# Where a unit's column-quarter products stand: spread over the unit, or all at its end

## The chip, the core and the metric

The kernel runs on one core of a Trainium2 chip. The metric is the device time of one execution in microseconds (us), the median over several runs; a separate execution was recorded by the hardware profiler, and all rows below come from it. PE is TensorE (PEld its weight loads), DVE is VectorE, ACT is ScalarE, POOL is GpSimd, SP is SyncE, whose queue issues the loads.

## The reference

One inference step of a two-layer decoder. Layer 0 is a gated linear recurrence; layer 1 is a stick-breaking attention block. It handles one new sequence of 512 positions (the prompt) and eight running sequences with 4 new tokens each (the samples, 32 rows in all), each of which has 1024 earlier positions in a paged cache. What matters here is the attention of the samples over the cached pages:

```python
z = jnp.einsum('bqkgd,bskd->bkgqs', qb, k).astype(jnp.float32) / math.sqrt(HEAD_DIM)
z = z + bias.astype(jnp.float32)[None, :, :, None, None]
log_keep = jnp.where(mask, jax.nn.log_sigmoid(-z), 0.0)
suffix = lax.cumsum(log_keep, axis=4, reverse=True) - log_keep
attn = jnp.where(mask, jnp.exp(jax.nn.log_sigmoid(z) + suffix), 0.0)
o = jnp.einsum('bkgqs,bskd->bqkgd', attn.astype(v.dtype), v)
```

There are 16 query heads in 4 groups of key heads, a head has 128 columns, and a page has 128 positions. The output is multiplied with a gate and a last matrix; the query and gate projections are large matrix products over the 544 rows of prompt and samples together.

## The kernel before, in words

All large products are in three passes of float32 parts: a weight tile is split by ACT into a high part and by DVE into the rest, and PE multiplies high by high, high by low and low by high. A *unit* is 8 weight tiles of 128x128; each tile meets the 544 rows in two halves of 272 columns, so a unit is 8 x 2 x 3 = 48 products (`unit`, L799 to L801 in `three_pass`). Before a unit's first tile, before each tile `c` and after the last (`c == UT`, 8) the function `at_tile` places other work of PE between the products.

The last seventeen units of the projections of layer 1 (`n` from 63 to 79) carry the samples' attention; call them page units 0 to 16, `j = n - PAGES_AT`. Page unit `j` takes one cached page of four sequences for the keys of step `j`, and finishes the values of step `j - 2`:

- `key_turn(j, i)` (L1133) transposes key block `i` (4 transposes) from the page buffer `KPG[j % 2]` into the one PSUM tile `KT`; ACT (blocks 0 and 2, L1680) or DVE (blocks 1 and 3, L2294) copies it to one of the four places of `KPT`.
- `scores(j, i)` (L1143) multiplies the queries with a key block; its output goes to 32 of the 128 PSUM partitions for each of the four key heads: a product on a *column quarter*. A call has 4 products; each shows as 2 instructions.
- `weights_turn(j)` (L1151) transposes attention weights, `values(j)` (L1167, `weigh`) multiplies them with the value pages in `VPG`, on column quarters too, 16 products that show as 32 instructions. `new_values` does so for the samples' own new tokens.
- DVE's `logits(j)` (L2334) needs all four score blocks; then ACT (`keep_logs`), DVE (`run_sums`) and ACT (`weight_exp`, L1702) make the weights of the step, which PE turns two units later.
- After the values of steps 0 to 7, ACT's `sums_copy(0)` (L1714) empties the PSUM tile `OS`; in ACT's order it stands in page unit 9, ahead of `weight_exp(8)`, a copy of weights (L1710), a sigmoid with its two table loads, and the first key copy of unit 10.

The loads of this stage all stand in SP's one queue, in program order: for page unit `j` the four value pages of step `j - 1`, then the four key pages of step `j + 2`, then the weights of the unit three ahead. There is one buffer `VPG` and two buffers `KPG`, and so the queue waits:

```python
sp.wait_ge(kp_t, 4 * (j - 1))          # load_keys: the buffer's last key_turn
sp.wait_ge(d_pv, event(j - 1) + 1)     # load_values: the values before are done
if 1 <= j - 1 < NHALF:
    load_values(j - 1)
if 2 <= j + 2 < NHALF:
    load_keys(j + 2)
if n + 3 < D_UNITS:
    load_d(n + 3)
```

Each page has its own address, which SP reads from a table (L559) before it issues the transfer (L560). `key_turn(j, 0)`, the first work of unit `j`, waits for all four key pages of step `j`.

After page unit 16 come the last turns and values, the split of the gated output (`y2_split`, `y2_rest`, L2351), and the output projection.

Of the kernel before, what the change touches and what calls it, by code (L numbers as in the profile page):

```python
# [53 lines left out]
UT = 8  # L54
# [58 lines left out]
NHALF = 2 * NPAGE  # L113
# [23 lines left out]
def build(nc, a, out):  # L137
    ctx = ExitStack()
    with ctx:
# [224 lines left out]
        def event(j):  # L364

            return 1 + j + j // 8
# [5 lines left out]
        def query(k, b):  # L372

            return QS[:, k * P + b * GRP * NT:k * P + b * GRP * NT + QW]
# [421 lines left out]
        def _(pe):  # L796
# [328 lines left out]
            def key_turn(j, i):  # L1125

                c = 4 * j + i
                if i == 0:
                    pe.wait_ge(keys_in[j % 2], 64 * (j // 2 + 1))
                if c:  # L1130
                    pe.wait_ge(kp_even if c % 2 else kp_odd, (c - 1) // 2 + 1)
                for k in range(NKV):
                    ins = pe.transpose(KT[:, k * P:(k + 1) * P], KPG[j % 2][:, i, k * DH:(k + 1) * DH], IDN[:])  # L1133
                ins.then_inc(kp_t, 1)

            def scores(j, i):

                c = 4 * j + i
                pe.wait_ge(kp_odd if c % 2 else kp_even, c // 2 + 1)
                if i == 0:  # L1140
                    pe.wait_ge(d_zout, j + 1)
                for k in range(NKV):
                    ins = pe.matmul(SC[k * QW:(k + 1) * QW, i * P:(i + 1) * P], query(k, j // 8 * 4 + i),  # L1143
                                    KPT[:, c % 4, k * DH:(k + 1) * DH], start=True, stop=True)
                ins.then_inc(kp_used, 1)

            def weights_turn(j):
                pe.wait_ge(d_exp, j + 2)
                pe.wait_ge(d_wt_out, event(j))
                for i in range(4):  # L1150
                    ins = pe.transpose(WT[:, i * P:(i + 1) * P], DW[j % 2][:, i * P:(i + 1) * P], IDN[:])  # L1151
                ins.then_inc(d_wt, 1)

            def new_weights_turn(h):
                if h == 0:
                    pe.wait_ge(d_at, 1)
                    pe.wait_ge(arg_ready, NH * 4)
                else:
                    pe.wait_ge(d_wt_out, event(7) + 1)
                for i in range(4):  # L1160
                    b = 4 * h + i
                    ins = pe.transpose(WT[0:NS, i * P:(i + 1) * P], WNEW[:, b * NS:(b + 1) * NS], IDN[:])
                ins.then_inc(d_wt, 1)

            def weigh(e, i, v, first, last):
                for k in range(NKV):
                    ins = pe.matmul(OS[k * QW:(k + 1) * QW, i * P:(i + 1) * P], WPT[:, e % 2, i * P + k * QW:i * P + (k + 1) * QW],  # L1167
                                    v[:, k * DH:(k + 1) * DH], start=first and i == 0, stop=last and i == 3, skip_group_check=True)
                return ins

            def values(j):
                pe.wait_ge(d_wt_out, event(j) + 1)
                if j == NHALF - 1:
                    pe.wait_ge(last_values_in, 64)
                else:
                    pe.wait_ge(values_in, 64 * (j + 1))
                for i in range(4):
                    ins = weigh(event(j), i, (KPG[0] if j == NHALF - 1 else VPG)[:, i, :], False, j % 8 == 7)
                ins.then_inc(d_pv, 1)

            def new_values(h):
                e = 9 * h
                pe.wait_ge(d_wt_out, e + 1)
                if h == 0:
                    pe.wait_ge(o_out, NH)
                else:
                    pe.wait_ge(d_sums, 1)
                for i in range(4):
                    ins = weigh(e, i, VST, True, False)
                ins.then_inc(d_pv, 1)  # L1190

            def new_scores():
                pe.wait_ge(strip_out, SD0 + HEAD_STRIPS * NKV)
                pe.wait_ge(z_out, NH * 4)
                pe.wait_ge(d_rows, 1)
                pe.transpose(SC[:, NS:NS + 1 + NT], ROWS, IDN[0:1 + NT, 0:1 + NT]).then_inc(d_rows_t, 1)
                for b in range(NB):
                    for k in range(NKV):
                        ins = pe.matmul(SC[k * QW:(k + 1) * QW, b * NT:(b + 1) * NT], query(k, b), KST[:, k, b * NT:(b + 1) * NT],
                                        start=True, stop=True)  # L1200
                ins.then_inc(d_z, 1)

            def pages(j, c):

                if c == 0:
                    if j == 0:
                        new_scores()
                    if j < NHALF:
                        key_turn(j, 0)
                    if j >= 2:  # L1210
                        weights_turn(j - 2)
                    elif j == 1:
                        new_weights_turn(0)
                if c == 1 and j == 10:
                    new_values(1)
                if c == 4 and j < NHALF:
                    scores(j, 0)
                    scores(j, 1)
                if c == 4:
                    if j >= 2:  # L1220
                        values(j - 2)
                    elif j == 1:
                        new_values(0)
                if c in (2, 4, 6) and j < NHALF:
                    key_turn(j, c // 2)
                if c == 6 and j == 9:
                    new_weights_turn(1)
                if c == UT and j < NHALF:
                    scores(j, 2)
                    scores(j, 3)  # L1230

            pe.wait_ge(masks, 1)
            for n in range(4, D_UNITS):
                def at_tile(c):
                    attention(n, c)
                    if n >= PAGES_AT:
                        pages(n - PAGES_AT, c)
                if n % 2 == 0:
                    pe.wait_ge(strip_out, SD0 + n // 2 - 1)
                unit(D0 + n, n % 2, n // 2, range(n % 2 * UT, (n % 2 + 1) * UT), x_hi, x_lo, n % 2 == 0, n % 2 == 1,  # L1240
                     at_tile=at_tile)
# [1256 lines left out]
```

## Time and profile before

| what | value |
|---|---|
| median of 3 runs | 1776.43 us (1775.84 to 1777.09) |
| the profiled execution's own time | 1776.33 us |
| its span, first to last instruction | 1774.6 us |
| PE busy, share of the span | 97% |
| DVE, ACT, POOL busy | 60%, 50%, 13% |
| mean granted clock of TensorE | 0.99 |

The span is what the trace shows; 1.7 us of the execution's time lie outside it. Instructions of PE overlap, so their starts say more than their busy time: the distance from one start to the next is what an instruction costs. A group of rows that is marked with "x32" holds 32 instructions that follow one another. An idle time in brackets names what ended it.

### The profile page before, as it was taken

The numbers are of one execution on the slowest core, as the hardware profiler recorded it, in microseconds if no ns is written. First come the engines' busy times: TensorE is split into PE (matmuls) and PEld (weight loads), VectorE is DVE, ScalarE is ACT, GpSimd is POOL, SyncE is SP. The second block draws the span as 40 slices with busy tenths as digits, with TensorE's granted clock in tenths as the row PEclk, the third lists the DMA queues.
The fourth block names the chain that finished last, engine by engine and source line by source line (L and its number), as shares of the span: only waits on it lengthen the run. The fifth ranks groups of instructions, "written<-read, shape, count | busy, mean of one in ns | idle before, by whom it ended". The sixth has DMA issues, their size and how long they took to land.

```text
span 1774.6 us, 35741 instructions
## 1 busy us (share of the span) xinstructions
PE 1726.0 (97%) x14123; PEld 1673.3 (94%) x14123; DVE 1063.4 (60%) x1781; ACT 880.8 (50%) x1385; POOL 234.5 (13%) x182
## 2 busy tenths in 40 slices
PE   8999999999999999999999999999999999899997
PEld 7999999999999999999999999999998899799995
DVE  5676555675557632358856576665665666722365
ACT  6344443344434422345566666666675666622344
POOL 2000000000000011003132222322321121001110
PEclk9999999999999999999999999999999999999997
DMA  9232223323222232665522222222224787522565
GB/s 280 87 96 81 84 84 92 97 72 94 83 84 82 75 89 80 182 175 149 187 85 61 84 61 72 73 72 60 85 60 132 228 250 234 159 84 83 153 173 185
DMA packets 311715, 205.97 MB, mean 116 GB/s; under 512 B 9041, under 2 KB 287713, under 8 KB 311521
## 3 DMA queue, kind: packets, MB, share of 16 engines
q1 hardware_dynamic: 308668, 194.86, 37.6%
q0 software_dynamic: 2864, 9.15, 1.5%
q8 instruction: 76, 1.25, 0.3%
q10 hardware_dynamic: 68, 0.41, 0.1%
q14 instruction: 39, 0.31, 0.1%
HBM read 188.42 MB, written 15.97 MB: 115 GB/s over the span
## 4 chain that ended last, share of the span: by engine, by line
PE 42%; DVE 5%; issue 2%; ACT 1%; DMA 1%; SPq 0%; ACTq 0%; DVEq 0%
PE PS L799 11%; PE PS L801 11%; PE PS L800 10%; PE Z L1133 2%; DVE T L2198 1%; PE Z L1143 1%; PE Z L1167 1%; PE Z L1039 1%; PE Z L1070 1%; PE Z L1317 1%; PE Z L1036 1%; PE Z L1048 1%; PE Z L1037 1%; PE Z L1072 1%; PE Z L1071 1%
## 5 line engine op out<-in xcount | busy, mean ns | idle before, releaser
L799 PE MATMUL PS<-U,WS 128*128 128x272 f32 x3680 | 1082.2, 294 | 14.6 <-issue 3.4
L801 PE MATMUL PS<-U,WS 128*128 128x272 f32 x3680 | 1067.0, 290 | 0.0
L800 PE MATMUL PS<-U,WS 128*128 128x272 f32 x3680 | 1062.7, 289 | 0.0
L799 PEld LDWEIGHTS PS<-U,WS 128*128 128x128 f32 x3680 | 696.1, 189 | 21.3 <-issue 10.2
L800 PEld LDWEIGHTS PS<-U,WS 128*128 128x128 f32 x3680 | 696.4, 189 | 1.9
L801 PEld LDWEIGHTS PS<-U,WS 128*128 128x128 f32 x3680 | 695.0, 189 | 0.0
L1864 DVE TENSOR_TENSOR WS<-raw,WS 128x1024 fp32r<-128x1024 f32 (+1 forms) x202 | 256.7, 1271 | 314.8 <-ACT WS L1346 311.8
L1346 ACT ACTIVATE WS<-raw 128x1024 fp32r<-128x1024 f32 (+1 forms) x204 | 211.5, 1037 | 460.5 <-PE PS L801 460.4
L681 POOL TENSOR_TENSOR raw<-raw,GN 128x1024 f32<-128x1024 f32 x76 | 150.2, 1976 | 522.0 <-DMA raw<-in_b_w_in_dram 448.6
L703 POOL COPY T<-T 128x544 f32<-128x544 f32 x2 | 1.7, 864 | 609.9 <-ACT T L1491 561.2
L2210 DVE TENSOR_TENSOR T<-T,Z 128x256 f32<-128x256 f32 (+1 forms) x64 | 33.2, 519 | 62.0 <-PE Z L1049 61.4
L1680 ACT ACTIVATE KPT<-Z 128x512 f32<-128x512 f32 x32 | 19.1, 598 | 73.8 <-PE Z L1133 73.8
L706 POOL TENSOR_TENSOR T<-T 128x544 f32<-128x544 f32 x18 | 26.1, 1450 | 200.1 <-ACT T L1491 200.1
L1619 ACT ACTIVATE U<-T 128x256 fp32r<-128x256 f32 (+1 forms) x64 | 31.8, 496 | 39.5 <-DVE T L2195 39.5
L2198 DVE SCALAR_TENSOR_TENSOR T<-T 128x256 f32<-128x256 f32 (+1 forms) x64 | 44.8, 700 | 9.1 <-ACT T L1601 9.1
L1970 DVE SCALAR_TENSOR_TENSOR T<-T,CH 128x512 f32<-128x512 f32 x60 | 45.1, 752 | 7.7 <-DVE T L1968 2.5
L801 PE MATMUL Z<-U,GWS 128*128 128x272 f32 x160 | 46.0, 288 | 0.0
L799 PE MATMUL Z<-U,GWS 128*128 128x272 f32 x160 | 45.9, 287 | 0.0
L800 PE MATMUL Z<-U,GWS 128*128 128x272 f32 x160 | 45.8, 286 | 0.0
L2294 DVE COPY KPT<-Z 128x512 f32<-128x512 f32 x32 | 22.1, 689 | 38.0 <-PE Z L1133 38.0
L1133 PE MATMUL Z<-IDN,KPG 128*128 128x128 f32 x256 | 41.0, 283 | 2.2 <-DMA KPG<-in_cache_k_dram 2.2
L1601 ACT ACTIVATE T<-T 128x256 f32<-128x256 f32 (+1 forms) x64 | 31.8, 496 | 22.1 <-DVE T L2210 21.9
(298 smaller groups left out, 2156.7 us busy)
## 6 DMA issues: line engine op xcount, KB each, us to landing
raw<-in_a_w_in_dram SPq DMA_DIRECT2D x80, 512.0 KB, 3.9
raw<-in_b_w_in_dram SPq DMA_DIRECT2D x64, 512.0 KB, 4.0
raw<-in_a_w_out_dram SPq DMA_DIRECT2D x32, 512.0 KB, 3.9
KPG<-in_cache_k_dram SPq DMA_DIRECT2D x64, 256.0 KB, 3.0
raw<-in_b_w_out_dram SPq DMA_DIRECT2D x32, 512.0 KB, 4.0
VPG<-in_cache_v_dram SPq DMA_DIRECT2D x60, 256.0 KB, 3.3
T<-scratch_x SPq DMA_DIRECT2D x64, 136.0 KB, 3.5
RAW<-in_a_w_out_dram SPq DMA_DIRECT2D x12, 512.0 KB, 4.4
```

What stands on the lines that cost most here:

```text
L681: pool.tensor_tensor(raw[:, slot], raw[:, slot], g, ALU.mult).then_inc(w_fold, 1)
L799: pe.matmul(psum, w_hi, x_hi, start=first, stop=False)
L800: pe.matmul(psum, w_hi, x_lo, start=False, stop=False)
L801: return pe.matmul(psum, w_lo, x_hi, start=False, stop=last)
L1133: ins = pe.transpose(KT[:, k * P:(k + 1) * P], KPG[j % 2][:, i, k * DH:(k + 1) * DH], IDN[:])
L1346: nc.scalar.activation(WS[:, slot, 0, 0:tiles, :], raw[:, slot, 0:tiles, :], ACT.Copy).then_inc(w_high, 1)
L1601: nc.scalar.activation(T[:, 4, q], T[:, 3, q], ACT.Exp).then_inc(at_exp, 1)
L1619: nc.scalar.activation(U[:, 36, q], T[:, 2, q], ACT.Copy).then_inc(sp_high, 1)
L1864: V.tensor_tensor(WS[:, slot, 1, 0:tiles, :], raw[:, slot, 0:tiles, :], WS[:, slot, 0, 0:tiles, :].bitcast(F32), ALU.subtract).then_inc(w_ ...
L1970: V.scalar_tensor_tensor(xc[:, 0:SEQ], xp[:, k:k + SEQ], param(i, j, k), xc[:, 0:SEQ], ALU.mult, ALU.add)
L2198: V.scalar_tensor_tensor(T[:, 3, q], T[:, 0, q], 0.0, T[:, 1, q], ALU.min, ALU.subtract).then_inc(logs_ready, 1)
L2210: V.tensor_tensor(T[:, 3, q], T[:, 3, q], later_sum[:, q], ALU.subtract).then_inc(arg_ready, 1)
```

## The change

In `pages`, the calls on column quarters leave tile 4 (scores of key blocks 0 and 1, then values) and tile 1 (the new values in unit 10). All of them stand at the unit's end, after its last product: the new values, the values of two steps back, then the scores of all four key blocks. The key turns at tiles 0, 2, 4 and 6 and the weights' turn at tile 0 stay. No other engine's program and no load is changed.

```diff
@@ -1211,23 +1211,20 @@
-                if c == 1 and j == 10:
-                    new_values(1)
-                if c == 4 and j < NHALF:
-                    scores(j, 0)
-                    scores(j, 1)
-                if c == 4:
-                    if j >= 2:
-                        values(j - 2)
-                    elif j == 1:
-                        new_values(0)
                 if c in (2, 4, 6) and j < NHALF:
                     key_turn(j, c // 2)
                 if c == 6 and j == 9:
                     new_weights_turn(1)
-                if c == UT and j < NHALF:
-                    scores(j, 2)
-                    scores(j, 3)
+                if c == UT:
+                    if j == 1:
+                        new_values(0)
+                    if j == 10:
+                        new_values(1)
+                    if j >= 2:
+                        values(j - 2)
+                    if j < NHALF:
+                        for i in range(4):
+                            scores(j, i)
```

## Rows read from the trace of the kernel before

**Rows 1.** Stretches: length, busy time per engine, clock, DMA share, GB/s

```profile
core 0: us, PE busy (x) PEld busy (x) DVE busy (x) ACT busy (x) POOL busy (x), PEclk, DMA share, GB/s
1364.03:1367.44 3.41, 3.41 (x17) 3.16 (x17) 0.59 (x1) 2.26 (x4) 0.00 (x0) 0.50 0.82 263
1387.92:1527.96 140.04, 139.01 (x1757) 129.30 (x1753) 92.05 (x129) 87.41 (x127) 23.55 (x12) 1.00 0.78 234
1462.21:1475.21 13.00, 11.97 (x168) 10.66 (x165) 8.91 (x11) 6.80 (x10) 2.80 (x2) 1.00 0.74 218
```

**Rows 2.** Waits of SP's queue, page units: us, times, longest

```profile
SPq L559 <- PE Z L1167: 20.1, 13, 3.2
```

**Rows 3.** PE in order of time, page unit 8: start, length, instructions

```profile
1440.67 0.66 PE L1133 MATMUL Z<-IDN,KPG 128*128 128x128 f32 x4
...
1442.98 0.29 PE L801 MATMUL PS<-U,WS 128*128 128x272 f32 x1
...
1443.47 0.37 PE L799 MATMUL PS<-U,WS 128*128 128x272 f32 x1
...
1444.94 0.29 PE L801 MATMUL PS<-U,WS 128*128 128x272 f32 x1
1445.15 0.64 PE L1143 MATMUL Z<-KPT,QS 128*32 128x128 f32 x16
1445.62 1.06 PE L1167 MATMUL Z<-VPG,WPT 128*32 128x128 f32 x32
1446.60 0.66 PE L1133 MATMUL Z<-IDN,KPG 128*128 128x128 f32 x4
1447.02 0.37 PE L799 MATMUL PS<-U,WS 128*128 128x272 f32 x1
...
1450.43 0.29 PE L801 MATMUL PS<-U,WS 128*128 128x272 f32 x1
...
1451.22 0.66 PE L1133 MATMUL Z<-IDN,KPG 128*128 128x128 f32 x4
```

**Rows 4.** The chain that ended last, from page unit 15's end: start, length

```profile
1527.45 0.57 PE Z L1143 x16
...
1529.14 0.63 ACT T L1683
...
1552.11 0.56 PE PS L799
```

**Rows 5.** SP's queue in order of time, page units 7 and 8

```profile
1436.88 3.85 SPq L560 DMA_DIRECT2D VPG<-in_cache_v_dram  x4
1441.49 3.63 SPq L560 DMA_DIRECT2D KPG<-in_cache_k_dram  x4
1445.16 0.43 SPq L450 DMA_DIRECT2D raw<-in_b_w_in_dram  x1
1447.44 3.99 SPq L560 DMA_DIRECT2D VPG<-in_cache_v_dram  x4
```

**Rows 6.** Issue to landing: last key page, units 2, 13, 5, 7; weights' median

```profile
KPG<-in_cache_k_dram SPq DMA_DIRECT2D x1, 256.0 KB, 3.5
...
KPG<-in_cache_k_dram SPq DMA_DIRECT2D x1, 256.0 KB, 4.3
...
KPG<-in_cache_k_dram SPq DMA_DIRECT2D x1, 256.0 KB, 4.5
...
KPG<-in_cache_k_dram SPq DMA_DIRECT2D x1, 256.0 KB, 2.9
...
raw<-in_b_w_in_dram SPq DMA_DIRECT2D x11, 512.0 KB, 5.4
```

**Rows 7.** ACT in order of time, page units 9 and 10

```profile
1458.34 0.59 ACT L1714 ACTIVATE T<-Z 128x512 f32<-128x512 f32 x1
...
1460.23 0.59 ACT L1710 ACTIVATE WPT<-Z 32x512 f32<-32x512 f32 x1 [0.78 <-PE Z L1162]
...
1464.10 0.60 ACT L1680 ACTIVATE KPT<-Z 128x512 f32<-128x512 f32 x1
```

**Rows 8.** PE in order of time, waits at unit 1's start and unit 2's end

```profile
1363.88 0.97 PE L1133 MATMUL Z<-IDN,KPG 128*128 128x128 f32 x4 [1.31 <-DMA KPG<-in_cache_k_dram]
...
1387.56 0.42 PE L1143 MATMUL Z<-KPT,QS 128*32 128x128 f32 x8 [1.17 <-DVE KPT L2294]
```

## The prediction

> **What bounds the kernel now.** I read the stretches first, for the units that the change touches. Page units 3 to 15 take 140.04 us, and PE is busy in 139.01 of them [rows 1]: here PE's order is the time. Then the waits of SP's queue: thirteen times, 20.1 us in all, the reading of a page address waits for PE's value products (L1167) [rows 2]. So the load queue runs at PE's pace, with some 1.5 us to spare per unit. Third, PE in order of time in a regular unit, unit 8, from 1440.67 to 1451.22: 10.55 us [rows 3]. The reader is to see that nothing in it waits, and what the change of product costs. Last, the chain that ended last, where the stage ends. From the last scores at 1527.45 the chain goes over ACT and DVE to the first ordinary product at 1552.11; PE's work of unit 16 isn't on it [rows 4]. So what the change does counts up to unit 15's end, and what it does to PE in unit 16 is hidden by those 24 us of DVE and ACT.
>
> **What PE saves.** From an ordinary product past a full-width turn to the next is 1443.47 - 1442.98 = 0.49 us. Past scores, values and a turn at tile 4 it is 1447.02 - 1444.94 = 2.08. At the end, from the last product past two score blocks to the next turn, it is 1451.22 - 1450.43 = 0.79 [rows 3]. After the change tile 4 has the turn alone, 0.49. At the end stands one group of 64 instead of groups of 48 and 16. A group of 48 takes 1446.60 - 1444.94 = 1.66 from product to turn, and 16 more cost what x32 takes over x16, 1.06 - 0.64 = 0.42; so 2.08. Sum before 2.08 + 0.79 = 2.87, after 0.49 + 2.08 = 2.57: 0.30 less, a regular unit of 10.25. That is one way in and out of the column quarters saved. No product is removed, and none added.
>
> **What moves, and who waits for it.** The scores only come later within their unit. Key copies get more time before them, and `logits` still follows the last block. The values are another matter: SP's next value pages wait for them, and behind these stand the next-but-one unit's key pages and the weights.
>
> The chain, each step before the change: the values end at 1445.62 + 1.06 = 1446.68, and the first value page is issued at 1447.44, 0.76 later. From there to the last key page, eight issues on: the stretch before runs from 1436.88 to 1441.49 + 3.63, less the last issue's own 0.3 to 0.4 (the weights' issue beside it takes 0.43), so 1444.8, which is 7.9 us [rows 5]. The last key page of units 2 to 13 (twelve, first and last of them shown) lands 2.9 to 4.5 after its issue, 3.5 in the mean [rows 6]. Sum 0.76 + 7.9 + 3.5 = 12.16 us from the end of unit j's values to the first moment of unit j + 2. Now these values end at unit 8's 6.01 (1446.68 - 1440.67), so unit j + 2 is 4.54 + 10.55 = 15.1 away: 2.9 to spare.
>
> After the change the values are followed only by the scores, twice 0.42, less 0.08 by which the turn starts ahead of their recorded end: 0.78. Unit j + 2 is 0.78 + 10.25 = 11.03 away. The chain of 12.16 is 1.13 too long. The next unit's chain starts one unit later and runs on its own, so the 1.13 are paid once in two units: 0.57 a unit, 10.82 instead of 10.55, **0.27 more**. The wait stands at a unit's first key turn; one more ordinary unit ahead hides it no longer.
>
> Of this sum the landing is the step in doubt, since the trace of before has it under another overlap. Below, 2.9 (the shortest last page): chain 11.56, 10.52 a unit. Above, 4.5: 13.16, 11.32 a unit. I take the mean, 3.5: the same eight issues precede it and the same weights follow it. The Trainium skill, page "DMA: Bandwidth & Descriptors", section "Anatomy of one DMA — SWDGE (gpsimd) path", puts a transfer at about 2.0 us and its bytes at 436 GB/s, an estimate of 2.6 for 256 KB, taken on GpSimd's queue. By it the chain would be 11.3, a unit 10.37, and the kernel some 2 us faster; the rows of this trace are all above it.
>
> The mean also flatters: a short landing gives nothing back, because a unit can't be under 10.25, and a long one is paid in full. With start(j+2) as the later of start(j+1) + 10.25 and start(j) + 9.47 + chain(j), and each of the twelve chains at its own length (11.5 to 13.4), unit 16 begins 2.5 later than with the mean.
>
> The weights are issued after the keys and land 5.4 later [rows 6], two us behind the key pages, that is two us into a unit; they belong to a unit after that one, so the fold on POOL and the splits hide it. It costs if that landing slips by another us. The value pages have a whole unit: no cost.
>
> **Unit 10.** ACT's `sums_copy(0)` waits for the values of step 7, in mid-unit 9 now, at its end after. Queued behind it are `weight_exp(8)`, the weights' copy, a sigmoid with two table loads and unit 10's first key copy. From 1458.34 to 1464.70 these take 6.36, of which 0.78 is a wait that will be over: 5.58 [rows 7]. The values end 0.78 before unit 10, so the key copy ends 4.8 into it. Its second key turn needs that; by unit 8 it would stand after the product at 1442.98, 2.4 into the unit [rows 3]. So PE waits some 2.4. Unit 10 without this is 10.25 and 0.87 for the new values (32 x 0.026), 11.1; with it 13.5, beside 13.00 now, which has a wait for DVE in it [rows 1].
>
> **The sum**, from unit 3's start to unit 15's end. Units 3 and 15 take 10.25 each (the keys of unit 4 hang on a unit that ends with a wait for DVE, which the moved values fill [rows 8]; unit 16 has no keys). Units 4 to 9 and 11 to 14 are 10 x 10.82 = 108.2, unit 10 is 13.5: 142.2. Against 140.04 that is +2.2, with the uneven landings +4.7. Unit 2 saves 0.3: +4.4. On the execution's own 1776.33 this gives 1780.7, and as the median of the runs lies 0.1 above it, **1781**. Its own range, by landings of 3.1 and 4.2 in the mean, is 1778 to 1786.
>
> **Rivals.**
>
> *Keys in time (faster).* If the chain is no longer than 11.03, PE keeps its saving: eleven units of 10.25, unit 9 with its extra turn 10.7, unit 10 with no wait 11.1: 134.6, that is -5.5 and 0.3 of unit 2: 1770.6. For it: all of PE's rows. Against it: the shortest landing already makes 11.56. It decides at a landing of 2.4.
>
> *About even.* Landings at 2.9 throughout: 10 x 10.52 + 20.5 + 13.5 = 139.2, -0.8 and 0.3: about 1775. For it: four of the twelve last pages land within 3.2, and a slower unit spreads the transfers. Against: the weights follow 0.4 behind the last key page as now.
>
> *The clock falls.* At unit 1's start PE waited 1.31 for keys, behind unit 0's column quarters [rows 8], and the granted clock was 0.50 over the next 3.41 us [rows 1], the 1.2 GHz level: half the work of that stretch, 1.7 us, was lost. At unit 2's end a wait of 1.17 left the clock alone: 1.00 from there on. After the change a long landing makes waits of 1 to 2.5 at that very place, behind a longer group of quarters. Five such drops would cost 8.5; as a slowed unit then waits less for its keys, I count half: 1785.
>
> **How the numbers follow.** Forecast 0.50, even 0.22, clock 0.18, keys in time 0.10. A measurement tells 0.2% from no change here, 3.55 us: 1772.9 to 1780. Slower is the clock's 0.18 and 0.42 of the forecast, 0.60; same is 0.22 and the forecast's 0.08, 0.30; faster 0.10. The range from 1774 to 1789 leaves out the packing gain and the worst of the clock.
>
> **What would show it.** Right: PE waiting for key pages at L1133 in units 5 to 15, most in every second one, some 0.6 in the mean; SP's values issued at a unit's very start; groups of 64 on column quarters, a turn at tile 4 of 0.49; a wait for ACT's key copy in unit 10. Wrong: no wait at L1133, or a wait at other lines. A fold on POOL that now lies beside DVE's `run_sums` and slows it, or a weight split that holds up ACT's key copy, would make it slower still, with PE waiting at tiles 4 and 6 or at the scores.

## The result, and the profile after

| what | before | changed |
|---|---|---|
| median | 1775.84 us (7 runs, 1773.33 to 1777.09) | 1783.12 us (7 runs, 1778.81 to 1786.37) |
| ratio to before, 95% interval | | 1.0041 [1.0028, 1.0055] |
| the profiled execution | 1776.33 us, span 1774.6 | 1780.71 us, span 1779.0 |
| the changed kernel again, another series | 1775.29 us (21 runs) | 1779.98 us (11 runs, 1776.70 to 1783.83), 1.0025 [1.0015, 1.0034] |

The change makes the kernel slower, by 0.41% in the first series and 0.25% in the second; the forecast was 1781, 0.3%. Both intervals exclude no change; the second reaches down to 0.15%.

The stretches of the changed kernel first, with the columns of [rows 1]: page units 3 to 15, unit 10, and 3.41 us behind the longest wait for keys.

```profile
core 0: us, PE busy (x) PEld busy (x) DVE busy (x) ACT busy (x) POOL busy (x), PEclk, DMA share, GB/s
1388.34:1533.67 145.33, 135.90 (x1756) 130.08 (x1753) 90.58 (x129) 89.29 (x127) 23.01 (x12) 1.00 0.76 230
1465.06:1478.73 13.67, 11.68 (x168) 10.73 (x165) 7.37 (x11) 9.00 (x13) 2.65 (x2) 1.00 0.68 203
1410.83:1414.24 3.41, 3.41 (x29) 3.41 (x30) 0.36 (x1) 2.68 (x5) 1.59 (x1) 1.00 0.98 326
```

The thirteen units take 145.33 instead of 140.04 [rows 1], yet PE's busy time falls from 139.01 to 135.90. It works less and waits more: 9.4 us of the stretch are idle, against 1.0. What for, the waits of the changed kernel between 1375 and 1545 say (us, times, longest):

```profile
PE Z L1133 <- DMA KPG<-in_cache_k_dram: 4.2, 3, 1.9
PE Z L1133 <- issue: 2.8, 2, 1.4
PE Z L1143 <- DVE KPT L2291: 1.9, 2, 1.5
PE Z L1133 <- ACT KPT L1677: 1.7, 1, 1.7
PE Z L1151 <- ACT WPT L1707: 0.3, 1, 0.3
```

L1133 is the key turn. 7.0 us stand at a unit's first key turn, for pages (where "issue" is named, no profiled event came last, but the unit's last page had landed 0.1 us before); 2.0 in unit 10 for ACT. PE in order of time shows where (L1167 values, L1143 scores):

```profile
1374.53 1.08 PE L1167 MATMUL Z<-VST,WPT 128*32 128x128 f32 x32
1375.43 1.06 PE L1143 MATMUL Z<-KPT,QS 128*32 128x128 f32 x32
1376.42 0.66 PE L1133 MATMUL Z<-IDN,KPG 128*128 128x128 f32 x4
...
1387.99 0.43 PE L1143 MATMUL Z<-KPT,QS 128*32 128x128 f32 x8 [1.45 <-DVE KPT L2291]
1388.34 0.66 PE L1133 MATMUL Z<-IDN,KPG 128*128 128x128 f32 x4
...
1398.61 0.66 PE L1133 MATMUL Z<-IDN,KPG 128*128 128x128 f32 x4
...
1410.83 0.63 PE L1133 MATMUL Z<-IDN,KPG 128*128 128x128 f32 x4 [1.88 <-DMA KPG<-in_cache_k_dram]
...
1432.65 0.63 PE L1133 MATMUL Z<-IDN,KPG 128*128 128x128 f32 x4 [1.17 <-DMA KPG<-in_cache_k_dram]
...
1454.38 0.63 PE L1133 MATMUL Z<-IDN,KPG 128*128 128x128 f32 x4 [1.12 <-DMA KPG<-in_cache_k_dram]
...
1469.84 0.66 PE L1133 MATMUL Z<-IDN,KPG 128*128 128x128 f32 x4 [1.65 <-ACT KPT L1677]
...
1490.50 0.63 PE L1133 MATMUL Z<-IDN,KPG 128*128 128x128 f32 x4 [1.44 <-issue]
...
1512.41 0.63 PE L1133 MATMUL Z<-IDN,KPG 128*128 128x128 f32 x4 [1.34 <-issue]
```

The reader is to see two things. The group is one: values, scores, next turn, with nothing between. And the waits for pages stand at the starts of units 5, 7, 9, 12 and 14, the units between having none of note: unit 3, without one, is 1398.61 - 1388.34 = 10.27 long, unit 4, that ends in one, 1410.83 - 1398.61 = 12.22.

The queue behind it, SP in order of time, units 4 and 5:

```profile
1398.91 3.63 SPq L560 DMA_DIRECT2D VPG<-in_cache_v_dram  x4
1403.32 3.63 SPq L560 DMA_DIRECT2D KPG<-in_cache_k_dram  x4
1407.00 1.79 SPq L450 DMA_DIRECT2D raw<-in_b_w_in_dram  x1
1409.55 2.54 SPq L560 DMA_DIRECT2D VPG<-in_cache_v_dram  x3
```

The value pages go out 0.30 after unit 4's first turn (1398.61); before, they went out 1447.44 - 1440.67 = 6.77 into a unit, and the keys behind them had the rest of it and all of the next [rows 3, 5]. The last key page of unit 5 goes out at 1406.6 and lands at 1410.58; PE starts unit 5 at 1410.83.

### The profile page after: what moved, and what is told of

Its sections match the earlier page's. It is cut to its first block, busy times and chain, and to the rows that moved or that the text cites. A ratio compares the mean times of both kernels' runs of the same rounds, so it can differ in the third digit from the quotient of the medians.

```text
span 1779.0 us, 35741 instructions
## 1 busy us (share of the span) xinstructions
PE 1720.3 (97%) x14123; PEld 1672.6 (94%) x14123; DVE 1061.0 (60%) x1781; ACT 882.8 (50%) x1385; POOL 235.2 (13%) x182
## 4 chain that ended last, share of the span: by engine, by line
PE 39%; DVE 5%; issue 2%; ACT 2%; SPq 1%; DMA 1%; ACTq 0%; DVEq 0%
PE PS L799 10%; PE PS L801 10%; PE PS L800 10%; PE Z L1133 1%; DMA KPG<-in_cache_k_dram 1%; DVE T L2195 1%; SPq L559 1%; PE Z L1039 1%; PE Z L1070 1%; SPq L560 1%; DVE Y L2442 1%; PE Z L1167 1%; PE Z L1036 1%; DVE WS L1861 1%; PE Z L1048 1%
## 5 line engine op out<-in xcount | busy, mean ns | idle before, releaser
L1133 PE MATMUL Z<-IDN,KPG 128*128 128x128 f32 x256 | 39.5, 277 | 11.5 <-DMA KPG<-in_cache_k_dram 7.0
L2195 DVE SCALAR_TENSOR_TENSOR T<-T 128x256 f32<-128x256 f32 (+1 forms) x64 | 44.8, 700 | 9.2 <-ACT T L1598 9.2
L2192 DVE SCALAR_TENSOR_TENSOR T<-T 128x256 f32<-128x256 f32 (+1 forms) x64 | 35.1, 549 | 15.4 <-ACT T L1590 15.4
```

The costliest lines, as they stand in the source:

```text
L2192: V.scalar_tensor_tensor(T[:, 2, q], T[:, 0, q], 0.0, T[:, 1, q], ALU.max, ALU.add).then_inc(sp_ready, 1)
L2195: V.scalar_tensor_tensor(T[:, 3, q], T[:, 0, q], 0.0, T[:, 1, q], ALU.min, ALU.subtract).then_inc(logs_ready, 1)
```

## The experiments

The cause that the prediction names is the load queue's order together with the place of the values; the main rival at this point was PE's or DVE's own order at the unit's end. Two edits take the suspected waits away one at a time, alone and together: the order of the loads, and the place of `sums_copy(0)`.

**The changed kernel again** (`e9_again`), unedited, for a second profile.

> The changed kernel as it is, profiled a second time. The first profiled execution was 4.4 us above the one of before, the medians 7.3. If the clock is what is missing, a longer execution shows the granted clock at 0.50 behind one or more of the waits for key pages in units 4 to 15, each worth up to 1.7 us. If landings are, the clock stays at 1.00 there and the waits for key pages are longer or more numerous than the 7.0 us of the first profile. If neither is seen, the profile falls near 1781 again and the difference stays open. Median expected at 1783, with a spread of 1778 to 1787.

1779.98 us, where 1783 was expected. The stretch of units 3 to 15 takes 144.55 us, and the waits between 1375 and 1545 are these:

```profile
PE Z L1133 <- issue: 3.6, 6, 1.0
PE Z L1133 <- ACT KPT L1677: 3.0, 2, 1.6
PE Z L1133 <- DMA KPG<-in_cache_k_dram: 2.1, 3, 1.1
PE Z L1143 <- DVE KPT L2291: 1.5, 1, 1.5
```

No half clock in these units, and 5.7 us for pages instead of 7.0, now spread over nine unit starts, the largest 1.13 and 1.00 in units 5 and 6, one behind the other. In the first series the medians lie 7.3 us apart and the profiled executions 4.4, 2.9 less. This second profile bears out neither theory, but it is of an execution of 1779.61 us, no longer than the first, so for the longer ones they stay open. The second wait for ACT is new, in unit 14, 1.39 us. The weights of that unit came late: POOL's fold starts at 1513.89, ACT's split waits 2.66 for it, and the key copy stands behind the split. This is ACT of the second profile:

```profile
1516.37 1.06 ACT L1343 ACTIVATE WS<-raw 128x1024 fp32r<-128x1024 f32 x1 [2.66 <-POOL raw L681]
1517.33 0.58 ACT L1677 ACTIVATE KPT<-Z 128x512 f32<-128x512 f32 x1
```

**All keys first in the queue** (`e1_keys_first`).

```diff
+                if 2 <= j + 2 < NHALF:
+                    load_keys(j + 2)
                 if 1 <= j - 1 < NHALF:
                     load_values(j - 1)
-                if 2 <= j + 2 < NHALF:
-                    load_keys(j + 2)
```

> The changed kernel, with the key pages of step j + 2 put ahead of the value pages of step j - 1 in SP's queue. Theory 1 (the key pages come late because they stand behind value pages that now wait for the unit's end): no wait for key pages at L1133 from unit 5 on, regular units of 10.25 us, unit 10 still about 13.6, units 3 to 15 in some 137, the kernel 3 us faster than before (1773). Rival, transfers: the same 2.5 MB per unit are now bunched and each is slow whatever the order; the keys stay late, units of 10.6 to 10.8, no gain against before. Rival, clock: with the waits gone nothing more is to be had from it than theory 1 says; with waits left the granted clock would fall in the stage.

1778.26 us (12 runs), 1.0021 [1.0013, 1.0030], where 1773 was expected. The waits for key pages are gone, as the theory says. But the waits of this kernel between 1375 and 1545 have two that weren't expected (of the first, 1.46 stand at the end of unit 2, as in the changed kernel):

```profile
PE Z L1143 <- DVE KPT L2291: 3.1, 2, 1.6
PE Z L1167 <- DMA VPG<-in_cache_v_dram: 3.0, 3, 1.8
```

Now the value pages are late (L1167), since they stand behind the keys; I hadn't worked out their margin. And unit 10 takes 15.35 us, more than in the changed kernel: 1.65 for ACT, and then 1.61 for DVE's key copy at its scores (the split order below has the same 1.61, and its rows show where it comes from).

**The same, with the sums copied a unit later** (`e2_keys_first_sums_late`).

```diff
+                if j == 10:
+                    sums_copy(0)
                 if 0 <= j < NHALF:
                     key_copy(4 * j + 2)
...
-                if j == 9:
-                    sums_copy(0)
```

> As the run before, and ACT's copy of the first value sums moved from page unit 9 to page unit 10, ahead of that unit's second key copy. Theory 1 with the step on unit 10 (ACT's queue stands behind the moved values): unit 10 falls from 13.6 to about 11.1 us, all units are PE's own, the kernel some 5.5 us faster than before (1770.5). Rival, unit 10 is long because of its extra value products and a wait for DVE, as before the change: it stays at 12.5 or more, and this run gives the time of the run before it.

1773.10 us (11 runs), 0.9989 [0.9980, 0.9999], where 1770.5 was expected: 5.2 less than the one before in the same series. Unit 10 falls from 15.35 to 11.14 us, without a wait in it. The waits for value pages stay, 3.1 us.

**The sums alone** (`e4_sums_late`): the changed kernel with this second edit only.

> The changed kernel with ACT's copy of the first value sums moved from page unit 9 to page unit 10, SP's order as in the change. Theory 1 with the step on unit 10: unit 10 falls from 13.7 us to about 11.5, the alternate waits for key pages at L1133 stay in all other units; some 2 us faster than the changed kernel (about 1781), slower than before. Rival (the long unit 10 gives the transfers time, and what it saves is waited for at the keys of units 11 and 12): no gain, 1783.

1779.62 us (8 runs), 1.0026 [1.0015, 1.0036]. Unit 10 is 11.70 us, the stretch 141.80; the waits for key pages stay, in nearly every unit, 6.6 us in all. By the medians this can't be told from the changed kernel's second series (1779.98); by the stretch it is 2.8 to 3.5 us less. As long as pages are late, PE's time won in unit 10 is partly spent on the next wait for them: unit 11 now starts with one of 0.49, where both profiles of the changed kernel have none.

**Two key pages ahead of the values, two behind** (`e8_keys_split`): `load_pages` and `load_keys` take the blocks to load.

```diff
+                if 2 <= j + 2 < NHALF:
+                    load_keys(j + 2, range(2))
                 if 1 <= j - 1 < NHALF:
                     load_values(j - 1)
                 if 2 <= j + 2 < NHALF:
-                    load_keys(j + 2)
+                    load_keys(j + 2, range(2, 4))
```

> The changed kernel with the split load order alone (two key pages, four value pages, two key pages, weights); the sums copy stays in unit 9. If the load order and the sums copy are two separate costs, no product waits for a page, regular units take 10.27 us, and unit 10 keeps its wait for ACT: 13.5 to 15.4 us instead of the 11.14 that it takes with both edits, so 1772.7 to 1774.5 us in all. The rival, that the sums copy costs only while the key pages are late, has unit 10 near 11.2 us and the kernel at 1770.3.

1774.54 us (11 runs), 0.9994 [0.9985, 1.0003], and 5.4 less than the changed kernel in the same series. Between 1375 and 1545 no product waits for a page of either kind. Its stretches, the start of unit 1 (for the last section), units 3 to 15 and unit 10:

```profile
1365.28:1368.69 3.41, 3.41 (x17) 3.38 (x16) 0.00 (x0) 3.35 (x6) 0.00 (x0) 0.50 0.77 235
1388.25:1527.25 139.00, 135.40 (x1756) 130.12 (x1752) 91.65 (x129) 88.95 (x127) 23.19 (x12) 1.00 0.79 238
1460.57:1475.92 15.35, 11.74 (x168) 10.70 (x165) 9.09 (x11) 9.00 (x13) 4.00 (x2) 1.00 0.66 201
```

139.00 - 15.35 = 123.65 for the other twelve units: eleven of 10.26 to 10.28 and unit 9, with its extra turn, of 10.70. What is still lost stands in unit 10, where PE waits for ACT and for DVE:

```profile
1465.35 0.66 PE L1135 MATMUL Z<-IDN,KPG 128*128 128x128 f32 x4 [1.66 <-ACT KPT L1679]
...
1475.57 0.42 PE L1145 MATMUL Z<-KPT,QS 128*32 128x128 f32 x8 [1.61 <-DVE KPT L2293]
```

The second wait has its cause on DVE, which takes 2.44 us for one step of the gate's work (0.72 in unit 10 of both profiles of the changed kernel) while POOL folds the next weights, so that the key copy behind it is late. DVE and POOL of this run:

```profile
1471.66 2.44 DVE L2257 TENSOR_TENSOR T<-T 128x544 f32<-128x544 f32 x1
```

```profile
1471.44 2.08 POOL L683 TENSOR_TENSOR raw<-raw,GN 128x1024 f32<-128x1024 f32 x1 [8.44 <-DMA raw<-in_b_w_in_dram]
```

In the changed kernel's profiles that fold ran only after this step, from 1478.00 and from 1476.30. So unit 10 took 13.67 and 13.16 where the fold fell behind this step, and 15.35, here and with the keys first, where it fell beside it.

**Both** (`e7_keys_split_sums_late`): the split order and the later sums copy.

> The changed kernel with SP's queue in the order two key pages, four value pages, two key pages, weights, and ACT's copy of the first value sums in page unit 10. Theory 1: the first two key pages fill the time in which the queue waited for the values; the values are issued when their buffer is free, the last key page some 2 us earlier than in the change, about 1.3 us ahead of its turn. No regular wait for pages in PE: regular units of 10.25, unit 10 about 11.1, units 3 to 15 in 134.5 to 136, the kernel 4 to 5.5 us faster than before (about 1770.5). Rival, transfers: waits for pages of 0.5 us and more remain in every second unit, no better than keys first with the sums late (1773).

1770.29 us (10 runs, 1767.78 to 1773.60), 0.9973 [0.9963, 0.9982]: faster than both kernels. Units 3 to 15 of it, and unit 10:

```profile
1385.56:1520.52 134.96, 134.96 (x1756) 130.14 (x1753) 90.42 (x129) 89.15 (x127) 23.02 (x12) 1.00 0.82 245
1458.05:1469.19 11.14, 11.14 (x169) 10.79 (x165) 7.32 (x11) 6.07 (x10) 1.92 (x1) 1.00 0.78 228
```

PE is busy in the whole of it. Beside `e4_sums_late`, in the same series, the order of the loads alone is worth 9.3 us; of this the two profiles show 141.80 - 134.96 = 6.84 in units 3 to 15, and the rest lies before and behind them.

**Keys first, in the kernel before** (`e3_before_keys_first`): the edit of `e1_keys_first`, with the products in their old places.

> The kernel before, with the key pages ahead of the value pages in SP's queue and nothing else. Theory 1: the keys had some 2.9 us to spare, PE waits for none of the loads, so no change (within 1.5 us of before), regular units of 10.55. Rival, transfers: if the order of loads in itself speeds up or slows down what PE or POOL see, it shows here, 3 us or more either way.

1852.85 us (5 runs), 1.0436 [1.0422, 1.0449]: far from the expectation. SP's queue of this kernel, and under it its PE, both in order of time:

```profile
1480.10 3.63 SPq L560 DMA_DIRECT2D VPG<-in_cache_v_dram  x4
1483.77 0.43 SPq L450 DMA_DIRECT2D raw<-in_b_w_in_dram  x1
1492.76 3.98 SPq L560 DMA_DIRECT2D KPG<-in_cache_k_dram  x4
1497.52 3.64 SPq L560 DMA_DIRECT2D VPG<-in_cache_v_dram  x4
```

```profile
1491.43 0.60 PE L1133 MATMUL Z<-IDN,KPG 128*128 128x128 f32 x4
...
1504.76 1.51 PE L1167 MATMUL Z<-VPG,WPT 128*32 128x128 f32 x24 [5.59 <-DMA VPG<-in_cache_v_dram]
```

The keys wait for the last key turn of their buffer, at tile 6 (1491.43), and the values, which could have gone at tile 4, stand behind them and are wanted at the next unit's tile 4. So PE waits in almost every unit, up to 6.1 us, and the granted clock falls with it: 0.88 in the mean of these thirteen units, which take 218.99. In the changed kernel the values are wanted half a unit later, and the same edit does not make it slower: 1778.26 beside 1779.98 and 1783.12, in other series, though with 3.0 us of waits for values.

**Scores ahead of the values in the group** (`e5_scores_first`).

```diff
                 if c == UT:
+                    if j < NHALF:
+                        for i in range(4):
+                            scores(j, i)
                     if j == 1:
...
-                    if j < NHALF:
-                        for i in range(4):
-                            scores(j, i)
```

> The changed kernel with the group's order turned: the scores of the four key blocks first, then the values. PE has the same products in the same groups. Theory 1: the values end 0.84 us later in the unit, SP's queue with them, so a pair of units waits 0.84 more, in ten such units 4 us: about 1787, waits for key pages at L1133 of 1.8 to 2.7 in every second unit, and more drops of the granted clock are possible. Rival (the wait is set by the transfers' bunching, not by when the values end): no change against the changed kernel, 1783; or faster, as the logits get their scores earlier.

1795.22 us (4 runs), 1.0107 [1.0091, 1.0122]. Its waits between 1375 and 1545:

```profile
PE Z L1133 <- issue: 8.2, 6, 2.6
PE Z L1143 <- DVE KPT L2291: 8.1, 7, 2.3
PE Z L1133 <- DMA KPG<-in_cache_k_dram: 2.3, 2, 1.8
```

The waits for key pages rise from 7.0 to 10.5 us, near the 4 that the theory asks for; what it missed is the second row. The scores of block 3 now meet DVE's key copy seven times before it is ready, 8.1 us. With the values in front, 0.9 us of work (1374.53 to 1375.43 above), such a wait is seen twice, 1.9 us. All seven stand in even units: there DVE has three more operations between its weight split and that key copy (L2255 to L2257, 1.45 us in unit 4), while in odd units the copy follows the split directly. In unit 2, with the longest wait (2.33), the split itself took 2.95 beside POOL's fold. The granted clock fell twice as well, for 3.4 us each, behind this wait of 2.33 and one of 2.59 for pages. Units 3 to 15 take 158.38, 13.05 more than in the changed kernel: in them the waits for keys are 3.6 longer, those for DVE 5.3, and the half clock costs 3.4, 12.3 in all.

**Values left at tile 4** (`e6_values_at_4`): the kernel before with only its scores moved to the end.

```diff
-                if c == 4 and j < NHALF:
-                    scores(j, 0)
-                    scores(j, 1)
...
                 if c == UT and j < NHALF:
-                    scores(j, 2)
-                    scores(j, 3)
+                    for i in range(4):
+                        scores(j, i)
```

> The values stay at tile 4 (the new values of unit 10 at tile 1), only the scores of all four key blocks stand at the unit's end; SP's order as before. Theory 1: two groups on column quarters as before, so PE saves nothing, and SP's wait ends in mid-unit as before, so nothing is late: within 1.5 us of before, regular units of 10.5. Rival, the moved scores (a later key copy or later logits) cost time: slower by 3 us or more, with PE waiting at the scores or DVE at the logits.

1776.35 us (11 runs), 1.0005 [0.9997, 1.0014]. Regular units stay at 10.55 to 10.56: there are still two groups on column quarters, so nothing is saved, and no wait for key pages appears. Its profile has one more wait for DVE's key copy, 1.08 in unit 12; the interval has room for it. By the median, moving the scores is neutral; the loss comes with the values.

## Why the prediction was right, point by point

*What PE saves.* Forecast 10.25 for a unit; 10.27 in unit 3, and 10.26 to 10.28 in eleven units of the split order. One entry and exit of the column quarters is worth the 0.28 to 0.30 that the rows gave.

*What moves, and who waits.* Right in place and cause, and near in size. The last key pages of units 2 to 13 landed 3.0 to 4.0 us after their issue, 3.6 in the mean; forecast was 3.5. (The Trainium skill, page "DMA: Bandwidth & Descriptors", section "Anatomy of one DMA — SWDGE (gpsimd) path", would give an estimate of 2.6 for 256 KB, by a fit for GpSimd's queue; none of these twelve, on SP's queue, agrees, so the trace decides.) In the first profile the wait came once in two units, 1.12 to 1.88 us where 1.13 stood for the mean landing. In the second, with landings of 2.8 to 4.7 (3.4 in the mean), it was spread over nine of the ten unit starts, so "once in two units" was one way in which such a sum can fall. In all, ten units were to lose 5.7 us to it with even landings and some 8.2 with uneven ones: the two profiles have 7.0 and 5.7. That the queue's order is the cause is shown by the split order: same products, same loads, no wait, 5.4 us less.

*Unit 10.* Forecast 13.5, measured 13.67 and 13.16, from ACT's row of work as named. ACT of the changed kernel, with the values of step 7 ending the first wait:

```profile
1464.33 0.60 ACT L1711 ACTIVATE T<-Z 128x512 f32<-128x512 f32 x1 [4.34 <-PE Z L1167]
...
1465.93 1.28 ACT L1655 ACT_TABLE_LOAD   x1
...
1469.19 0.60 ACT L1677 ACTIVATE KPT<-Z 128x512 f32<-128x512 f32 x1
```

PE's second turn of unit 10 follows at 1469.84. Without the wait the unit was to take 11.1; it takes 11.14. That the whole unit came out near 13.5 is partly luck: in `e1_keys_first` and `e8_keys_split`, with the same products and the same wait for ACT, POOL's fold fell beside DVE's work and it took 15.35. The kernel before has such a meeting too: its wait for DVE in unit 10 stands behind a copy that took 1.78 us (L2259; 0.18 in the changed kernel) during a fold.

*The sum.* 142.2, with uneven landings 144.7; measured 145.33 and 144.55. Two terms were missed, and they are small. Unit 9 has an extra turn, 0.43 (10.70 against 10.27), which stood only in the rival's sum. And the 0.3 of unit 2 did not come: its scores of block 3 waited for DVE as before, 1.45 instead of 1.17 [rows 8], and the saving went there. Against that units 0 and 1 together took 0.9 less, which I had not counted. The stage began 1.3 later than before and what follows it took 1.3 less; together the profiled execution is 4.4 above that of before, the forecast's +4.4. That it is the same figure is luck: the stretch gave 5.3 and 4.5 in the two profiles, and the parts that the sum did not have happen to make up the difference. The mechanism does not rest on it.

*Unit 16 and after.* From unit 16's start to the ordinary product that ends the chain over ACT and DVE it was 1557.83 - 1533.67 = 24.16, before 1552.11 - 1527.96 = 24.15 [rows 4], though the values of step 14 came at its end: its work is hidden, as said. To the end of all it was 1779.0 - 1533.67 = 245.3, before 1774.6 - 1527.96 = 246.6; the 1.3 less lies just behind that product. Before, the clock was 0.50 from 1551.80 to 1555.20, over that product and those behind it; in the changed kernel such a stretch, from 1552.40 to 1555.80, had ended two us ahead of it.

*The rivals.* "Keys in time" did not occur, but its price was right: 134.6 for the stretch and 1770.6 in all, and the kernel in which the pages and the sums are in time has 134.96 and 1770.29. "About even" fell with the landings. "The clock falls": 1.00 behind the wait of 1.88, the third stretch shown, and nowhere lower in units 3 to 15 of either profile. For longer executions, which no profile shows, this rival stays open. The last paragraph's warning, a weight split that holds up ACT's key copy, came true in one unit of the second profile (1.39 us).

*What stays open.* The first series' median lies 7.3 above before, the profile 4.4; the second series' 4.7. What fills the rest of the first series no profile shows. The record has the mean granted clock of each execution: of the seven, the longest (1786.37 us) has the lowest, 0.988, the shortest (1778.81) the highest, 0.995, the profiled one 0.993 and the median one 0.991. So some of this spread goes with the clock; where in the execution it fell is not known, and that the change causes it is not shown.

## What to carry to other kernels

A product that is moved moves the release of its buffer, and with it everything that stands behind that load in an in-order queue: work out for each load the slack from issue to first use before moving anything, and for both kinds of page, not only the one that the change touches (my first repair moved the wait from the keys to the values). The place of a product and the order of the loads are one choice: keys first cost 4.4% with the products in their old places, and with the new ones and the later sums copy the kernel is 0.1% faster. A small saving on the bounding engine appears only when all of its suppliers are early enough; here it came out only after two other edits, with 5.4 us in all (1775.64 to 1770.29, one series). The two profiles have 5.08 of it in units 3 to 15: 1.86 in unit 10 (13.00 to 11.14), where the kernel before also waits 1.03 for DVE, and 3.22 in the twelve others.

## What the runs showed of the hardware

The same wait at the same place can lower the clock or not. At unit 1's first key turn PE waited 1.93 us in the split order, and the clock was 0.50 (the 1.2 GHz level) over 3.41 us just behind it; in the changed kernel's second profile it waited 1.99 and the clock stayed at 1.00 (2.4 GHz). Unit 1 took 11.79 in the one and 10.23 in the other, 1.56 less. The changed kernel alone shows both: in its first profile it waited 1.75 there, and the clock was 0.50. The split order's stretch stands with that experiment; those of the changed kernel's two profiles, first and second, are below.

```profile
1364.67:1368.08 3.41, 3.41 (x17) 3.16 (x18) 0.20 (x1) 2.16 (x4) 0.00 (x0) 0.50 0.71 238
```

```profile
1365.50:1368.91 3.41, 3.41 (x29) 3.36 (x30) 0.42 (x2) 2.68 (x5) 0.00 (x0) 1.00 0.80 241
```

So the wait's length alone does not tell whether a drop follows.

The second finding is what took unit 2's saving. DVE's weight split took 2.94 us where all 202 take 1.26 in the mean (1.22 in unit 10), while POOL's fold ran from 1382.46 to 1384.80; three more operations follow, and then the key copy of block 3. DVE and then POOL of the changed kernel, in order of time:

```profile
1382.95 2.94 DVE L1861 TENSOR_TENSOR WS<-raw,WS 128x1024 fp32r<-128x1024 f32 x1
...
1387.25 0.68 DVE L2291 COPY KPT<-Z 128x512 f32<-128x512 f32 x1
```

```profile
1382.46 2.34 POOL L681 TENSOR_TENSOR raw<-raw,GN 128x1024 f32<-128x1024 f32 x1 [5.04 <-DMA raw<-in_b_w_in_dram]
```

The Trainium skill, page "GPSIMD Engine Reference", section "1. Specifications", says that GpSimd's SBUF interfaces are shared with VectorE, with contention for VectorE instructions that have two SBUF inputs, as this one has; the rows agree, with 1.7 us lost at this meeting. The split order's unit 10 has a second one, with 2.44 us instead of 0.72, and unit 2 of the kernel before a third, with the same 2.44 for that step: so its wait there [rows 8] was of this kind too, and unit 2 stayed as long. In the three the DVE operation ends 1.09, 0.58 and 0.57 us after the fold, a little less than it takes alone, as if it had done nothing before. No run here moved the fold alone to test it.
